# The mLSTM heads of a hybrid backbone written out, with another order of splits, gates and state stores at a head's end

**Trace summary.** One profiled execution on the slowest core, in us unless ns is written; L12 is line 12 of the kernel. 1 busy time (PEld: TensorE's weight loads), 2 busy tenths in 40 slices (PEclk: granted clock), 3 DMA queues, 4 the chain that ended last, 5 costly groups with the idle time before them and its releaser, 6 DMA issues.

```text
span 2961.6 us, 41710 instructions
## 1 busy us (share of the span) xinstructions
PE 2625.3 (89%) x15831; PEld 2172.8 (73%) x15831; DVE 1213.8 (41%) x1844; ACT 937.2 (32%) x1758; POOL 1298.0 (44%) x837
## 2 busy tenths in 40 slices
PE   5998988879999995977998998998999698988887
PEld 3976666769989994976946955964974597866667
DVE  4144434336787775123124313413313203355552
ACT  2234334135565554012312311311311102344421
POOL 3534233535665563523416505613622554444442
PEclk8999999889999997977999999999999799999989
DMA  6243543246444542311212211111121222200011
GB/s 220 72 148 103 159 144 114 87 61 153 122 113 119 137 110 80 97 34 44 72 38 72 72 52 66 63 66 57 58 80 39 82 89 79 58 18 18 23 50 64
DMA packets 315639, 246.83 MB, mean 83 GB/s; under 512 B 63454, under 2 KB 291344, under 8 KB 313972
## 3 DMA queue, kind: packets, MB, share of 16 engines
q1 hardware_dynamic: 309040, 211.69, 24.7%
q10 hardware_dynamic: 2404, 21.22, 1.8%
q0 software_dynamic: 4064, 12.05, 1.7%
HBM read 220.69 MB, written 24.22 MB: 83 GB/s over the span
## 4 chain that ended last, share of the span: by engine, by line
PE 75%; DVE 10%; issue 4%; POOL 3%; ACT 3%; DMA 2%; POOLq 1%; SPq 0%; ACTq 0%; DVEq 0%
PE ps L247 16%; PE ps L249 15%; PE ps L248 15%; PE ps L2147 4%; PE ps L1021 4%; PE ps L1052 2%; PE ps L2158 2%; PE ps L2091 2%; PE ps L1035 2%; PE ps L2107 2%; POOL w_hi L269 2%; DVE room L1693 1%; PE ps L1000 1%; PE ps L464 1%; DVE room_r L664 1%
## 5 line engine op out<-in xcount | busy, mean ns | idle before, releaser
L247 PE MATMUL ps<-h_hi,w_hi 128*128 128x320 f32 x1744 | 573.0, 329 | 65.2 <-DVE h_lo L571 39.8
L248 PE MATMUL ps<-h_lo,w_hi 128*128 128x320 f32 x1744 | 548.3, 314 | 0.0
L249 PE MATMUL ps<-h_hi,w_lo 128*128 128x320 f32 x1744 | 548.1, 314 | 0.0
L269 POOL TENSOR_TENSOR w_hi<-ring,ones 128x1024 fp32r<-128x1024 f32 (+1 forms) x142 | 280.5, 1975 | 495.2 <-DMA ring<-in_ml_w_in_dram 112.6
L247 PE MATMUL ps<-room_r,w_hi 128*128 128x320 f32 (+1 forms) x1280 | 416.1, 325 | 66.6 <-DVE room_r L664 38.3
L248 PE MATMUL ps<-room_r,w_hi 128*128 128x320 f32 (+1 forms) x1280 | 409.0, 319 | 0.0
L249 PE MATMUL ps<-room_r,w_lo 128*128 128x320 f32 (+1 forms) x1280 | 408.6, 319 | 0.0
L247 PEld LDWEIGHTS ps<-h_hi,w_hi 128*128 128x128 f32 x1744 | 337.0, 193 | 77.9 <-issue 58.0
L270 POOL TENSOR_TENSOR w_lo<-ring,w_hi 128x1024 fp32r<-128x1024 f32 (+1 forms) x142 | 350.6, 2469 | 11.1
L248 PEld LDWEIGHTS ps<-h_lo,w_hi 128*128 128x128 f32 x1744 | 337.3, 193 | 0.6
L249 PEld LDWEIGHTS ps<-h_hi,w_lo 128*128 128x128 f32 x1744 | 336.2, 193 | 0.0
(11 more groups left out here) (339 smaller groups left out, 4641.5 us busy)
## 6 DMA issues: line engine op xcount, KB each, us to landing
ring<-in_ssd_w_in_dram SPq DMA_DIRECT2D x48, 512.0 KB, 4.5
ring<-in_ml_w_in_dram SPq DMA_DIRECT2D x48, 512.0 KB, 4.5
room<-acs_rows SPq DMA_DIRECT2D x80, 256.0 KB, 6.3
ring<-in_mla_w_in_dram SPq DMA_DIRECT2D x24, 512.0 KB, 4.8
hT<-in_ada_w_dram SPq DMA_DIRECT2D x8, 1536.0 KB, 7.0
yT<-in_ada_w_dram SPq DMA_DIRECT2D x8, 1536.0 KB, 11.2
x_rows<-xT ACTq DMA_DIRECT2D x8, 1280.0 KB, 7.9
xT<-x_rows ACTq DMA_DIRECT2D x4, 2560.0 KB, 9.1
```

Of the source, the lines that this page charges most:

```text
L247: pe.matmul(dst, a_hi, b_hi, start=start, stop=False)
L248: pe.matmul(dst, a_hi, b_lo, start=False, stop=False)
L249: return pe.matmul(dst, a_lo, b_hi, start=False, stop=stop)
L269: pool_t.after(pool.tensor_tensor(hi, raw, one.broadcast_to(raw.shape), ALU.mult))
```

**Timings so far.**

| what | value |
|---|---|
| median of 3 runs | 2961.68 us (2961.37 to 2962.19) |
| the profiled execution | 2963.19 us, span 2961.6 us |
| TensorE matmul busy | 2625.3 us, 89% of the span |
| VectorE busy | 1213.8 us, 41% |
| ScalarE busy | 937.2 us, 32% |
| GpSimd busy | 1298.0 us, 44% |
| granted TensorE clock, mean | 0.94 |

**Computes.**

```python
def mlstm_mixer(h, w_in, gate_b, conv_w, conv_b, w_q, w_k, w_v, norm_g, skip, w_out, c0, n0, m0):
    xm, o_pre, z, gates = jnp.split(h @ w_in, [ML_INNER, 2 * ML_INNER, 3 * ML_INNER], axis=-1)
    xc = jax.nn.silu(centred_dwconv(xm, conv_w, conv_b))
    q, k = head-wise products of xc with w_q, w_k          # k times DH ** -0.5
    v = head-wise product of xm with w_v
    h_f, c_f, n_f, m_f = mlstm_scan(...)                   # forward, and h_b ... backward
    hh = (h_f + flip(h_b)) * jax.nn.sigmoid(o_pre)
    hh = headwise_layernorm(hh, norm_g)
    out = ((hh + skip * xc) * jax.nn.silu(z)) @ w_out
    return out, c (2, 4, 512, 512), n (2, 4, 512), m (2, 4)
```

**Patch.** The loops over heads become Python loops, so each head's code is written out, with constants where registers were; `enter`, `leave` and the `apart` marks go. GpSimd no longer issues the state stores: `head_stores` issues them from SP, behind the loads of the next head's two xm slabs (in the last head behind the loads of the first two output slabs, which `out_slab` issues). At a head's end GpSimd waits for `m_ln_ready`, splits the first of the next slabs, makes the gates, splits the second slab, then waits for the stores. After the last head the second split comes behind the fence. ScalarE's wait for `m_y_ready` moves behind its copies of the first xm tile.

```diff
+        def out_slab(sp, w_out, kt, j):
+            n = SLAB // kt
+            slot, free, _, _ = slabs.take(HALVES)
+            sp.wait_ge(w_used, free)
+            apart(sp)
+            load_halves(sp, slot, columns(ring, slot, n),
+                        w_out.rearrange("(k p) n -> p k n", p=P)[:, :, j * n:(j + 1) * n], kt)
...
-            with sp.Fori(0, ML_HEADS) as h:
-                slabs.enter(h, HEAD_SLABS)
+            def head_stores(h):
+                sp.wait_ge(S["m_n_copied"], h + 1)
+                for d in range(2):
+                    sp.dma_start(out["new_mlstm_n"][0, 0, d, h:h + 1], m_nst[:, d * DH:(d + 1) * DH]
+                                 ).then_inc(S["m_stored"], 16)
+                for n in range(8):
+                    d, m = divmod(n, KH)
+                    sp.wait_ge(S["m_c_copied_v" if n % 2 else "m_c_copied_a"], 4 * h + 4 + n // 2 + 1)
+                    sp.dma_start(out["new_mlstm_c"][0, 0, d, h, m * P:(m + 1) * P], m_cst[n]).then_inc(S["m_stored"], 16)
+
+            for h in range(ML_HEADS):
                 for c in range(3):
+                    if h and c == 1:
+                        head_stores(h - 1)
...
-            slabs.leave(ML_HEADS)
-
+            out_slab(sp, t["ml_w_out"][0], KI, 0)
+            out_slab(sp, t["ml_w_out"][0], KI, 1)
+            head_stores(ML_HEADS - 1)
...
         def ml_pe(pe):
-            with pe.Fori(0, ML_HEADS) as h:
-                slabs.enter(h, HEAD_SLABS)
+            for h in range(ML_HEADS):
...
                     if kind == "xm":
-                        if i == 0:
-                            act.wait_ge(S["m_y_ready"], 4 * h + 4)
                         act.activation(m_raw[:, i, RAW_LAT:RAW_LAT + LAT], wide(b)[:, 0:LAT], ACT.Copy)
                         act.activation(m_raw[:, i, RAW_CTX:RAW_CTX + CTX], wide(b)[:, LAT:TOK], ACT.Copy
                                        ).then_inc(S["m_rd_a"], 1)
                         act.wait_ge(S["m_rd_a"], N_A * h + done)
+                        if i == 0:
+                            act.wait_ge(S["m_y_ready"], 4 * h + 4)
...
-                pool.wait_ge(S["m_n_copied"], h + 1)
-                apart(pool)
-                for d in range(2):
-                    pool.dma_start(out["new_mlstm_n"][0, 0, d, bass.ds(h, 1)], m_nst[:, d * DH:(d + 1) * DH]
-                                   ).then_inc(S["m_stored"], 16)
-                for n in range(8):
...
-                    pool.dma_start(dst, m_cst[n]).then_inc(S["m_stored"], 16)
-
-                split_slab(pool)
+                pool.wait_ge(S["m_ln_ready"], h + 1)
                 split_slab(pool)
                 for m in range(KH):
                     pool.wait_ge(S["m_a_ready"], 4 * h + 4 + m + 1)
...
                     ins.then_inc(S["m_y_ready"], 1)
+                if h < ML_HEADS - 1:
+                    split_slab(pool)
                 pool.wait_ge(S["m_stored"], 160 * h + 160)
...
-                    out_sync(sp, t["ml_w_out"][0], KI)
+                    out_sync(sp, t["ml_w_out"][0], KI, 1)
...
                 fence(pool, "pool")
+                if l % 3 == 2:
+                    split_slab(pool)
                 out_pool(pool, KD if l % 3 == 0 else KI, l % 3)
```

More of the change, by code:

```diff
@@ L592, in y_before, with out_sync @@
             return tiles_before(l) + (RANK_TILES, 0, KI)[l % 3]
-        def out_sync(sp, w_out, kt):
+        def out_slab(sp, w_out, kt, j):
[5 more added lines that the diff above has]
+                        w_out.rearrange("(k p) n -> p k n", p=P)[:, :, j * n:(j + 1) * n], kt)
+        def out_sync(sp, w_out, kt, done=0):
             n = SLAB // kt
             w = w_out.rearrange("(k p) n -> p k n", p=P)
-            tr = D_MODEL // n // 2
+            tr = D_MODEL // n // 2 - done
             with trips(sp, tr) as i:
@@ L603, in out_sync @@
                     apart(sp)
-                    load_halves(sp, slot, columns(ring, slot, n), w[:, :, bass.ds((2 * i + u) * n, n)], kt)
+                    load_halves(sp, slot, columns(ring, slot, n), w[:, :, bass.ds((2 * i + 2 * done + u) * n, n)], kt)
             slabs.leave(tr)
@@ L1885, in hybrid_flow_step @@
         PJ = len(kinds)
-        HEAD_SLABS = [HALVES] * 8 + [WHOLE] * 3 + [None]
         by_dve = [k in ("q", "v") for k in kinds]
@@ L1913, in ml_sync @@
                         sp.wait_ge(w_used, free)
-                        apart(sp)
                         load_halves(sp, slot, columns(ring, slot, 2 * P),
@@ L2183, in ml_pe @@
                     mm.then_inc(S["m_h_turned"], 1)
-            slabs.leave(ML_HEADS)
         def ml_act(act):
-            with act.Fori(0, ML_HEADS) as h:
+            for h in range(ML_HEADS):
                 done = 0
@@ L2265, in ml_dve @@
         def ml_dve(dve):
-            with dve.Fori(0, ML_HEADS) as h:
-                dve_t.enter(h, ML_DVE)
+            for h in range(ML_HEADS):
                 for n in range(KH):
@@ L2384, in ml_dve @@
                     ins.then_inc(S["m_a_ready"], 1)
-            dve_t.leave(ML_HEADS)
-        ML_DVE = 8 + 5 + 4 * 5 + 4 + 5 + 10 + 1 + 4 + 4
         def ml_pool(pool):
@@ L2391, in ml_pool @@
             split_slab(pool)
-            with pool.Fori(0, ML_HEADS) as h:
-                pool_t.enter(h, 1 + NT + KH + 16)
-                slabs.enter(h, HEAD_SLABS[2:] + HEAD_SLABS[:2])
+            for h in range(ML_HEADS):
                 for _ in range(6):
@@ L2434, in ml_pool @@
                     pool.wait_ge(S["m_a_ready"], 4 * h + 4 + m + 1)
-                    apart(pool)
                     for s, c in ((0, slice(0, LAT)), (1, slice(C_CTX, CONV))):
-                        y = yT[:, bass.ds(KH * h + m, 1), seg(s)].rearrange("p a b -> p (a b)")
+                        y = yT[:, KH * h + m, seg(s)]
                         ins = pool.tensor_tensor(y, y, m_xc[:, m, c], ALU.mult)
@@ L2441, in ml_pool @@
                     ins.then_inc(S["m_y_ready"], 1)
+                if h < ML_HEADS - 1:
+                    split_slab(pool)
                 pool.wait_ge(S["m_stored"], 160 * h + 160)
-            pool_t.leave(ML_HEADS)
-            slabs.leave(ML_HEADS)
         slabs = None
```

**Estimate beforehand.** TensorE, holding 75% of the chain, and its waits were taken as the bound. Gains of 31.0 us at three borders and 9.5 at the layer's end, 40.5 us, from 2961.68 gave 2921.2 us; range 2913 to 2932, holding about 0.87.

**Effect.** The kernel now needs 1.6% less time.

The kernel after takes 2913.72 us (median of 4 runs, 2913.03 to 2914.81), the kernel before 2961.52 us beside it (4 runs, 2960.41 to 2962.19). The ratio is 0.9839, with a 95% interval of 0.9822 to 0.9856: 47.8 us faster, where 40.5 us were forecast. The profiled span is 2911.5 us at a mean clock of 0.947.

A forecast was written before the change was run, and what follows sets the result against it.

The forecast's parts named there:

- the likeliest case: Whole kernel: the summed gains at borders and layer's end give 2921 us, range 2916 to 2927, chance 0.63.
- better than forecast: Rival, whole kernel: register and jump work falls away (4 us), low clock hides the fence split (2 us): 2915 us, chance 0.14.
- Stores moved at no cost, slab there, first split without a wait: Head borders: stores on the sync queue cost nothing, TensorE doesn't wait for the first split: 4.19 us, 11.7 over three.
- No low clock at the borders: Three borders: the clock drop after the wait for the first split goes, 3 x 2.5 = 7.5 us.
- the second dip: Three borders, at TensorE's wait before its third tile: the clock's dip goes, 3 x 1.4 = 4.2 us.
- Gates ahead of the second split: Three borders: earlier gates, with ScalarE's wait behind its copies, remove TensorE's 8.8 us of waits before the third tile.
- what is late next: Three borders: the second slab's split, beside VectorE's taps, makes TensorE wait 0 to 1 us, taken as 0.4, 1.2 in all.
- Early split leaves VectorE alone: Head borders: the earlier split doesn't slow VectorE's state copies and eight L2379; taken as nothing.
- the rival's mechanism: Rival, end of each head: the early split blocks VectorE's copies and L2379, one per GpSimd instruction: 2940 us, chance 0.05.
- Layer's end: mLSTM layer's end: gates 14.7 us earlier, the split beside L664 costs 4.0 to 6.4, taken as 5.2; net 9.5 us.
- The sign: mLSTM layer's end, profile after: L664's group takes 19 us or more for its sixteen.
- Loops written out, taken at 0 with 4 us either way: All four heads: writing out loads no more code; bounded at 4 us either way and taken as 0.

The follow-up runs named there:

- run 2: The kernel after with the ten state stores of each head back on GpSimd, in front of the first split: 2932.42 us (ratio 0.9908).
- run 3: The kernel after with both slabs split ahead of the gates at the three borders, the last head unchanged: 2911.7 us (ratio 0.9832).
- run 10: The kernel after without GpSimd's wait for `m_ln_ready` ahead of the first split: 2935.09 us (ratio 0.9914).
- run 6: The kernel after, with GpSimd splitting the second output slab at the mLSTM layer's end only after all sixteen y_lo are made: 2906.77 us (ratio 0.9817).
- run 1: The kernel before with only its head loops written out: 2949.23 us (ratio 0.9961).
- run 11: The kernel after with three empty semaphore increments on VectorE ahead of the maximum of the denominators (L2346): a single time of 2920.16 us.
- run 7: The kernel after with the second output slab split behind y_lo at the mLSTM layer's end and in both MLA layers' output stages: 2890.12 us (ratio 0.9768).
- run 12: The kernel after with the edits of run 3 and run 7 together: 2886.38 us (ratio 0.9747).
- run 5: The kernel after with both splits ahead of the gates at the borders and ScalarE's wait back in front of its copies: 2925.97 us (ratio 0.9878).

**Why the prediction was right, and where its terms were off.**

The time lies in the wide range of 2913 to 2932 us, but at its lower edge: 2913.7 us for 2921, seven us more gain than summed. It lies outside the likeliest case's own range of 2916 to 2927. The mechanisms of that case came true at the borders and at the layer's end; the number is nearer to the rival "better than forecast" (2915 us, chance 0.14), of which one half came true, the register work, and the other, a split hidden by the low clock, didn't. The misses are 2.5 us at the borders, 4.1 inside the heads and before them, 3.3 at the fence, and -1.7 for a dip and -0.9 for the rest of the layer's end. The gains outweigh the losses; the range held because it left 4 us for register work. By its own steps:

- **Stores moved at no cost, slab there, first split without a wait:** right. GpSimd's L269 follows L2381 with nothing between but the semaphore, and TensorE starts at once. Run 2 shows the edit's own worth (4.9 us a border, 8.3 us of start at the layer's end). The forecast of 4.2 us a border was right for looped code; in written-out code it would be 2.7 us, so part of those 11.7 us is the loops' and not the stores'.
- **No low clock at the borders:** right, the slices read 1.00. But the second dip was mis-sized. I read it at the first border (1.4 us) and took it three times. At the second and third the clock is at 0.50 for the whole slice behind the third tile, with 20 and 21 matmuls in 6 us. Windows of the kernel before:

```profile
1850.00:1856.00 6.00, 5.35 (x20) 5.36 (x21) 4.09 (x2) 3.01 (x6) 4.31 (x2) 0.50 0.37 130
2086.00:2092.00 6.00, 5.74 (x21) 5.74 (x22) 4.33 (x3) 2.63 (x5) 4.39 (x2) 0.50 0.33 114
```

  That is the 1.3 us by which each of these borders gained more than the first: 33.5 us for 31.0.
- **Gates ahead of the second split:** the 8.8 us went, but the step gave the credit to the wrong edit. Moving ScalarE's wait is enough (run 3), and with it the reordering loses 0.65 us a border: TensorE then waits 0.4 us for the second slab's second half, and in run 3 it doesn't. It is the part of the prediction on what is late next (the second split beside the taps, 0.4 us) that says so; I didn't turn it round and ask what the other order would cost.
- **Early split leaves VectorE alone:** right for L2388 and L2394. It is right only because of a wait that I took as given, `m_ln_ready`. Run 10 shows that the rival's mechanism is real one instruction earlier, at L2381. The Trainium skill, "SBUF — State Buffer", section "Who interferes with whom", says that `copy` and `tensor_scalar` can enter modes that use two ports, and that VectorE then contends with GpSimd for the pair of ports that the two share, although there is one input. Run 10 agrees for `tensor_scalar` (7.61 us for five, 2.37 alone). The prediction gave the rule for one input without this exception; for L2379, which reads PSUM, it holds all the same.
- **Layer's end:** 14.6 us for 14.7; the tile's loss 6.0 us for 5.2, and run 6 shows that it is wholly the split beside L673, over half of the 6.5 us by way of the low clock. TensorE's fourth chunk begins 10.9 us after GpSimd's first split, as read from the earlier trace rows; behind it the clock is low for another 3 to 4 us, so the loss is near the upper bound. The sign asked for 19 us or more for the sixteen, and it is 18.6: only the first four are held up. The 3.3 us between gate and ScalarE were overlooked: rows 9 had them (2320.66 to 2324.74) and I moved them along as the price of a fence.
- **Loops written out, taken at 0 with 4 us either way:** the step that failed most. Run 1 gives 11.5 us by the ratio (7.4 to 15.4), 10.6 us in its layer's steps. I bounded it by the loading of code, which isn't where it was: a head's stretch loads 12 blocks in the kernels before and after and in run 1. Between GpSimd's stores it was register and semaphore work, 0.17 us a store. Inside a head it is 0.35 us before the sums of L2152 (waits of 3.7 us before, 2.3 after) and 0.50 us before those of L2184 (8.9, 6.9), in waits for VectorE; 0.3 us of the latter are a lost race with a GpSimd instruction (run 11), and the rest, that it is register work too, is argued from the code and not shown. Together with the stores on SP only 4.1 us of it are left to see (3.4 + 0.7), because the store part is in the borders.
- **Dips elsewhere:** -1.7 us. In some heads the first products with c0 run partly at low clock (the first sixteen take 8.8 us in place of 7.1), in others not, and which head it is changes between runs of kernels that are the same up to there. What decides it stays open.

**What to carry to other kernels.**

When a wait of the bound engine goes away in a change with several edits, test each edit alone and the pair: here one of two was enough, and the other cost 2 us over three borders. Ask of each long GpSimd instruction which VectorE instructions lie beside it: a split behind the elementwise pass, not beside it, was worth 5 to 9 us in each of three stages (runs 6, 7 and 12 against after), and a wait that delays GpSimd was worth 21 us. And price register work where it stands in the chain, not by its length: a tenth of a us ahead of one VectorE instruction decided over 0.3 us four times.

**What the runs showed of the hardware.**

- GpSimd's drain at the fence lasts longer by about 0.08 us for each store that it has issued in the layer, though they had long landed: from the last gate to ScalarE's start it is 0.80 us with no store, 1.47 with 8, 1.62 with 10, 4.07 with 40. Whether the count starts at the fence before isn't shown, nor what the drain does in that time.
- A store issue costs GpSimd 0.54 us; six of them written out took 3.22 us, six in the loop 4.07 us.
- A VectorE `tensor_scalar` with one input, SBUF to SBUF, 128x512, is held up beside a GpSimd split (2.1 to 2.6 us for 0.54, run 10), a copy from PSUM of the same size is not (0.64 us each beside the split and without it).
- The clock also falls after a stop of 2.7 us (run 2: 0.87 and 0.79 in the two slices), but less is lost than after 3.6 to 4.2 us (before): 1.3 to 1.5 us against 2.2 to 2.4 in the first two tiles. It doesn't always fall: in run 5 it stays at 1.00 through a stop of 3.44 us at the first border and falls at equal stops of the other two.
- In the first output tile of the kernel after, with three stops of 0.5 to 1.0 us, the clock is at 0.50 for the first 12 us; without them (run 6), for some 3 us. How long is not fixed by the stops alone: with the same three stops in run 2 it is some 6 us, without any in run 12 some 6 us too.
